# Token rows scaled on ScalarE, expert results brought to tokens by TensorE products, slots of a strip renumbered

**Trace summary.** How to read it: one execution, slowest core, us unless ns; L and a number is a source line. 1 busy time by engine, 2 the same in 40 slices (tenths; PEclk the granted TensorE clock), 3 DMA queues, 4 the chain that set the end, 5 groups by cost and what they waited for, 6 DMA issues and landing times.

```text
span 1099.8 us, 21130 instructions
## 1 busy us (share of the span) xinstructions
PE 1057.3 (96%) x9190; PEld 686.9 (62%) x9190; DVE 314.7 (29%) x579; ACT 308.3 (28%) x574; POOL 241.2 (22%) x334
## 2 busy tenths in 40 slices
PE   7999999999999998999999999999988999999875
PEld 7888888888899886564554554554623544554431
DVE  5785644444558754401000010010000010010012
ACT  7868644434486872000100000000000000000011
POOL 9986300000078744400201001001001001000000
PEclk9999999999999998999999999999999999999998
DMA  9652995534425785899999999999999999999994
GB/s 302 188 181 79 392 352 187 168 143 146 140 65 163 283 324 196 325 417 406 412 421 417 419 419 417 420 419 420 417 420 418 420 419 419 419 420 419 420 421 172
DMA packets 81407, 357.59 MB, mean 325 GB/s; under 512 B 10044, under 2 KB 24590, under 8 KB 47648
## 3 DMA queue, kind: packets, MB, share of 16 engines
q1 hardware_dynamic: 76480, 344.15, 79.3%
q0 software_dynamic: 4656, 11.78, 3.2%
q10 hardware_dynamic: 176, 0.27, 0.1%
HBM read 349.83 MB, written 7.47 MB: 325 GB/s over the span
## 4 chain that ended last, share of the span: by engine, by line
PE 77%; DMA 9%; SPq 8%; ACT 3%; DVE 2%; issue 1%; DVEq 0%
PE bank L2802 30%; PE bank L2840 10%; SPq L772 8%; DMA ring<-in_moe_w_gate_dram 5%; PE bank L2278 4%; PE bank L2279 4%; PE bank L2280 4%; DMA ring<-in_moe_w_down_dram 2%; PE bank L2834 2%; PE bank L2395 2%; PE bank L2397 2%; PE bank L2298 2%; PE bank L2396 2%; PE bank L2297 2%; PE bank L2296 2%; PE bank L2252 2%
## 5 line engine op out<-in xcount | busy, mean ns | idle before, releaser
L2802 PE MATMUL bank<-ring,spare 128*32 128x512 f32 (+5 forms) x2758 | 267.1, 465 | 8.3 <-DMA ring<-in_moe_w_up_dram 4.6
L2802 PEld LDWEIGHTS bank<-ring,spare 128*32 128x32 f32 (+1 forms) x2758 | 147.5, 114 | 113.7 <-issue 71.4
L1119 ACT ACTIVATE high<-ring 128x2048 fp32r<-128x2048 f32 (+2 forms) x62 | 116.9, 1892 | 68.7 <-PE bank L2280 41.9
L892 POOL TENSOR_TENSOR low<-ring,high 128x512 fp32r<-128x512 f32 (+1 forms) x67 | 84.7, 1296 | 196.2 <-ACT high L1119 194.9
L1601 DVE TENSOR_TENSOR low<-ring,high 128x2048 fp32r<-128x2048 f32 (+2 forms) x38 | 85.6, 2257 | 55.0 <-ACT high L1119 52.4
L2840 PE MATMUL bank<-ring,hidT 128*32 128x512 f32 (+1 forms) x1120 | 93.0, 486 | 0.0
L2139 DVE TENSOR_TENSOR act_out<-bank,act_out 128x512 f32<-128x512 f32 (+3 forms) x37 | 20.0, 571 | 248.7 <-PE bank L2802 248.3
L1088 POOL DMA_INDIRECT expert_rows<-yrows,pair_idx x5 | 5.2, 1031 | 389.2 <-ACT yrows L1490 389.2
L2121 DVE STREAM_TRANSPOSE spare<-back 128x768 f32<-128x768 f32 (+1 forms) x7 | 6.0, 863 | 250.1 <-DMA back<-token_rows,quad_idx 250.1
L2802 PE MATMUL bank<-low_raw,spare 128*32 128x512 f32 (+5 forms) x714 | 73.8, 473 | 2.0 <-DMA low_raw<-in_moe_w_up_dram 2.0
L1514 ACT ACTIVATE hidT<-bank 128x512 f32<-128x512 f32 (+1 forms) x29 | 14.7, 590 | 213.7 <-PE bank L2815 213.7
(11 more groups left out here) (470 smaller groups left out, 1590.1 us busy)
## 6 DMA issues: line engine op xcount, KB each, us to landing
ring<-in_moe_w_gate_dram SPq DMA_DIRECT2D x58, 1024.0 KB, 28.0
ring<-in_moe_w_down_dram SPq DMA_DIRECT2D x58, 1024.0 KB, 26.2
ring<-in_moe_w_up_dram SPq DMA_DIRECT2D x48, 1024.0 KB, 27.2
ring<-in_w_in_dram SPq DMA_DIRECT2D x36, 512.0 KB, 5.3
low_raw<-in_moe_w_up_dram SPq DMA_DIRECT2D x17, 1024.0 KB
low_raw<-in_moe_w_gate_dram SPq DMA_DIRECT2D x13, 1024.0 KB
raw_slots<-in_moe_w_up_dram SPq DMA_DIRECT2D x12, 1024.0 KB, 27.6
low_raw<-in_moe_w_down_dram SPq DMA_DIRECT2D x12, 1024.0 KB
```

What stands on the lines that cost most here:

```text
L892: last = pool.tensor_tensor(low[:, n % SPLIT, at], slot(n)[:, at], high[:, n % SPLIT, at].bitcast(F32), ALU.subtract)
L1119: act.activation(high[:, n % SPLIT, 0:width], slot(n)[:, 0:width], ACT.Copy).then_inc(s["high_ready"], 1)
L2802: last = pe.matmul(bank[b][lo:lo + rows, at:at + width], x[:, k, slots:slots + rows], w, start=k == 0 and opens, stop=k == KD - 1 and shuts)
```

**Old kernel.**

| what | us |
| --- | --- |
| time, median of 3 runs | 1100.06 (1100.06 to 1100.56) |
| the profiled execution's own time | 1101.64 |
| span of its profile | 1099.8 |
| first expert product (line 2802) starts at | 437.09 |
| table read back: issued, used, first gather issued, gathered rows turned | 450.5, 458.1, 467.8, 497.0 |
| results of jobs 0 to 6 leave PSUM at | 527.2, 586.0, 673.9, 761.7, 829.3, 921.4, 1009.2 |
| job 7's last down product ends at | 1088.4 |
| TensorE's waits for weights after 437 us, all before a matmul | about 20 in sum, longest 1.6 |

**Reference program.**

```python
def moe_ffn(u, router, w_gate, w_up, w_down):
    t = u.reshape(-1, D)                      # 256 x 1024
    logits = (t @ router).astype(jnp.float32)
    top_v, top_e = lax.top_k(logits, TOP_K)   # TOP_K = 2
    top_w = jax.nn.softmax(top_v, axis=-1)
    ...
    def expert_block(args):
        xe, e = args
        return swiglu(xe, w_gate[e], w_up[e], w_down[e])   # 1024 -> 2816 -> 1024

    yb = lax.map(expert_block, (xb, block_e)).reshape(rows, D)
    out = jnp.zeros_like(t).at[row_tok].add((yb * row_w[:, None]).astype(t.dtype))
    return out.reshape(B, S, D)

# in reference(), second layer:
u = rms_norm(h, norm2_g[l])
h = h + moe_ffn(u, moe_router[j], moe_w_gate[j], moe_w_up[j], moe_w_down[j])
return rms_norm(h, final_norm_g)
```

**Patch.** GpSimd no longer scales the token rows: ScalarE does, and issues their two transfers. The expert_rows tensor is gone, with its zeroing (four writes of 512 KB near 118 us), the indirect writes of the results and the four transfers back. Instead VectorE makes, for the results of job j-1, matrices of zeros and ones (slot by token), TensorE multiplies the rows of yrows by them between the down pieces 4 to 7 of job j (one turn after a half job, four turns after a big one, each turn four matmuls), into the four PSUM banks whose gate values are used up, and VectorE adds the four banks to h. The next job's gate products wait for that addition. Within a strip of 32 slots, neighbouring ranks now lie eight partitions apart, and the table is read back by 12 transfers of eight partitions each.

```diff
--- before.py
+++ after.py
 
         tokens_q = tokens_d.rearrange("r (q d) -> (r q) d", q=4)
         xrows_q = xrows[:, :].rearrange("p (j d) -> p j d", j=4)
-        rows_h = rows_d.rearrange("r (n d) -> (r n) d", n=2)
-        rows_q = rows_d.rearrange("r (n d) -> (r n) d", n=4)
+        ones_at = [part[:, 768:1024].rearrange("p (t n) -> p t n", t=TT) for part in (yrows, xrows)]
 
-        ZEROED, TABLED = 80, 112
-
-        SLOTTED = 80
+        ZEROED = 16
+
+        SLOTTED = 272
...
-        def scatters_before(j):
-
-            return before_of(j, lambda m: 1 if m in HALF_JOBS else 2)
+        def turns_of(j):
+
+            return 1 if j - 1 in HALF_JOBS else 4
+
+        def turns_before(j):
+
+            return sum(turns_of(m) for m in range(1, j))
 
+        def slots_of(ap):
+
+            return ap.rearrange("p (r a b) -> p r a b", a=4, b=8)
+
+        def ranks_of(ap):
+
+            return ap.rearrange("p (r b a) -> p r a b", b=8, a=4)
...
@@ -1000,34 +1000,14 @@
             last.then_inc(s["consts"], 1)
 
 
-            by_row = tokens_d.rearrange("(t p) (b c) -> t p b c", t=TT, c=P)
-            for t, turned in enumerate((xT, table)):
-                pool.wait_ge(s["h_ready"], 8 + 2 * t + 2)
-                pool.wait_ge(s["rstd_ready"], 6 + t + 1)
-                if t == 0:
-                    pool.wait_ge(s["piece_used"], MOE0)
-                else:
-                    pool.wait_ge(s["logit_mm"], TT)
-                quads = turned.rearrange("p (q b) (k c) -> p b q k c", b=2, c=32)
-                feats = h[:, t, :].rearrange("p (q c b k) -> p b q k c", q=4, c=32, b=2)
-                for b in range(2):
-                    chain.done(pool.tensor_scalar(quads[:, b], feats[:, b], rstd[:, t, 0:1], None, ALU.mult))
-                chain.wait()
-                pool.dma_start(by_row[t, :, :, :], turned).then_inc(s["rows_written"], 16)
             for q in range(4):
...
-            pool.wait_ge(s["rows_written"], TABLED)
+            pool.wait_ge(s["tokens_in"], ZEROED)
+            pool.wait_ge(s["tokens_written"], 16 * TT)
...
@@ -1036,15 +1016,19 @@
                 for k in range(2):
                     pool.indirect_dma_start(slots_d[:, :], bass.IndirectOffsetOnAxis(place[:, t, k:k + 1], 0), pairs[:, t, k, :], None,
                                             bounds_check=P * E - 1, oob_is_err=False).then_inc(s["tokens_in"], 16)
-            pool.wait_ge(s["tokens_in"], 16 * 2 * TT)
-            pool.dma_start(table[:, :, 0:4], slots_d.rearrange("(p e) c -> p e c", e=E)[:, :, 0:4]).then_inc(s["tokens_in"], 16)
+            pool.wait_ge(s["tokens_in"], ZEROED + 16 * 2 * TT)
+            by_rank = slots_d.rearrange("(r b a e) c -> r a b e c", r=4, b=8, a=4)
+            for r in range(3):
+                for a in range(4):
+                    at = 32 * r + 8 * a
+                    pool.dma_start(table[at:at + 8, :, 0:4], by_rank[r, a, :, :, 0:4]).then_inc(s["tokens_in"], 16)
             pool.wait_ge(s["tokens_in"], SLOTTED)
             chain.done(pool.tensor_scalar(by_slot[:, 0, :], table[:, :, 2], -4.0, float(4 * S), ALU.mult, ALU.add))
-            chain.done(pool.tensor_scalar(by_slot[:, 1, :], table[:, :, 1], -4.0, float(8 * S), ALU.mult, ALU.add))
...
@@ -1077,34 +1057,8 @@
                     pool.indirect_dma_start(xrows_q[:, r, :], None, tokens_q[:, :], bass.IndirectOffsetOnAxis(quad_idx[:, r, n:n + 1], 0),
                                             bounds_check=4 * S - 1, oob_is_err=False).then_inc(s["tokens_in"], 16)
 
-            def scatter_rows(n):
-
-                if n - 1 in HALF_JOBS:
-                    pool.wait_ge(s["row_ready"], results_before(n))
-                    pool.indirect_dma_start(rows_h[:, :], bass.IndirectOffsetOnAxis(twin_idx[:, n - 1:n], 0), yrows[:, 0:512], None,
-                                            bounds_check=4 * S - 1, oob_is_err=False).then_inc(s["rows_written"], 16)
-                    return
-                pool.wait_ge(s["row_ready"], results_before(n - 1) + 1)
-                pool.indirect_dma_start(rows_h[:, :], bass.IndirectOffsetOnAxis(pair_idx[:, n - 1:n], 0), yrows[:, 0:512], None,
-                                        bounds_check=4 * S - 1, oob_is_err=False).then_inc(s["rows_written"], 16)
-                pool.wait_ge(s["row_ready"], results_before(n))
-                pool.indirect_dma_start(rows_q[:, :], bass.IndirectOffsetOnAxis(last_idx[:, n - 1:n], 0), yrows[:, 512:768], None,
-                                        bounds_check=8 * S - 1, oob_is_err=False).then_inc(s["rows_written"], 16)
-
             for n in range(1, E):
                 gather_rows(n)
-                scatter_rows(n)
-
-            by_tile = rows_d.rearrange("(t p k) d -> t p k d", t=TT, k=2)
-            for i in range(2 * TT):
-                if i == 0:
-                    pool.wait_ge(s["rows_written"], TABLED + 16 * scatters_before(E - 1))
-
-                    pool.wait_ge(s["xT_tr"], E - 1)
-                else:
-
-                    pool.wait_ge(s["h_ready"], 12 + i)
-                pool.dma_start(back[:, :], by_tile[i // 2, :, i % 2, :]).then_inc(s["back_in"], 16)
 
...
@@ -1469,6 +1423,21 @@
             u32_out(1)
             tile_rstd(1, 2, norm_sq[:, :])
 
+            by_row = tokens_d.rearrange("(t p) (b c) -> t p b c", t=TT, c=P)
+            for t, turned in enumerate((xT, table)):
+                act.wait_ge(s["h_ready"], 8 + 2 * t + 2)
+                act.wait_ge(s["rstd_ready"], 6 + t + 1)
+                if t == 0:
+                    act.wait_ge(s["piece_used"], MOE0)
+                else:
+                    act.wait_ge(s["logit_mm"], TT)
+                quads = turned.rearrange("p (q b) (k c) -> p b q k c", b=2, c=32)
+                feats = h[:, t, :].rearrange("p (q c b k) -> p b q k c", q=4, c=32, b=2)
+                for b in range(2):
+                    chain.done(act.activation(quads[:, b], feats[:, b], ACT.Copy, scale=rstd[:, t, 0:1]))
+                chain.wait()
+                act.dma_start(by_row[t, :, :, :], turned).then_inc(s["tokens_written"], 16)
+
             act.wait_ge(s["over_ready"], 1)
             for t in range(TT):
...
@@ -1479,7 +1448,8 @@
 
                 j = n - 1
                 act.wait_ge(s["places_ready"], 2)
-                act.wait_ge(s["rows_written"], TABLED + 16 * scatters_before(j))
+                if j:
...
@@ -1960,7 +1930,7 @@
             chain.wait()
             dve.wait_ge(s["rstd_ready"], 6 + TT)
             for t in range(TT):
-                last = dve.tensor_scalar(sel[:, t, 0:96], iota[:, 0:96], keys[:, t, 0:1], rstd[:, t, 0:1], ALU.is_equal, ALU.mult)
+                last = dve.tensor_scalar(slots_of(sel[:, t, 0:96]), ranks_of(iota[:, 0:96]), keys[:, t, 0:1], rstd[:, t, 0:1], ALU.is_equal, ALU.mult)
             last.then_inc(s["sel_ready"], 1)
...
             def finish(n):
 
-                dve.wait_ge(s["h_ready"], 12 + 2 * TT)
                 dve.wait_ge(s["piece_used"], N_FFN * n + MOE0)
                 dve.tensor_scalar(yrows[64:P, 0:512], bank[ACC_BANKS[0]][64:P, :], wslot[64:P, :], None, ALU.mult).then_inc(s["yl_ready"], 1)
                 for i, (t, half) in enumerate(LAST_ORDER):
...
-            def add_back(i):
-
-                dve.wait_ge(s["back_in"], 16 * (i + 1))
-                dve.tensor_tensor(h[:, i // 2, :], back[:, :], h[:, i // 2, :], ALU.add).then_inc(s["h_ready"], 1)
+            def slot_tokens(j):
+
+                if j > 1:
+                    dve.wait_ge(s["scat_ready"], turns_before(j))
+                else:
+                    dve.wait_ge(s["places_ready"], 2)
+                tokens = [twin_t] if j - 1 in HALF_JOBS else [pair_part[:, 0, :], by_part[:, 2, 1, :]]
+                for ones_, token in zip(ones_at, tokens):
+                    for t in range(TT):
+                        last = dve.tensor_scalar(ones_[:, t, :], iota[:, :], token[:, j - 1:j], float(-P * t), ALU.subtract, ALU.is_equal)
+                last.then_inc(s["ones_ready"], 1)
+
+            def add_rows(j):
+
+                dve.wait_ge(s["tokens_written"], 16 * TT)
+                dve.wait_ge(s["scat_ready"], turns_before(j + 1))
+                for t in range(TT):
+                    for n_half in range(2):
+                        at = slice(n_half * 512, n_half * 512 + 512)
+                        last = dve.tensor_tensor(h[:, t, at], bank[SCATTER_BANKS[2 * t + n_half]][:, :], h[:, t, at], ALU.add)
...
                     tokens_turned(j + 1)
+                    slot_tokens(j)
                 for b in range(5):
                     gated(j, b, 4)
-                if j == 0:
+                if j:
+                    add_rows(j)
+                else:
                     tokens_turned(1)
 
...
@@ -2174,13 +2163,14 @@
                     tokens_out(j)
                     dve.wait_ge(s["xT_tr"], j)
                     x_out(x_of(j), P)
-                elif kind == "last":
```

(87 more changed lines are left out.)

**Forecast.** The weight stream was taken to bound the kernel from job 0 to the end. Transfers back 5.0, result rows 4.4 and earlier start 3.5 made 12.9 us less: 1087.0 us forecast, range 1083.5 to 1093.0.

**After the run.** The kernel now needs 1.2% less time.

The changed kernel takes 1086.65 us (1086.12 to 1087.13, 4 runs), against 1100.06 us before: 13.4 us less, ratio 0.9876, 95% interval 0.9862 to 0.9891. The forecast was 1087.0 us. The profiled execution took 1086.73 us with a span of 1085.0 us; that of before had taken 1101.64 us with 1099.8 us, so the two traces lie 14.8 us apart, a little more than the medians.

A forecast was written before the change was run, and what follows sets the result against it.

The forecast's parts named there:

- The bound before the change: From job 0 to the end the weight stream bounds the kernel; in job 7 TensorE waits 0.53 us per piece.
- The bytes: Weight stream: four transfers back, 2.1 MB, 5.0 us; result rows of jobs 0 to 6, 1.85 MB, 4.4 us less.
- The start: Chain to job 0's selection: VectorE cast and one-hot, 2.04 and 1.88 us beside GpSimd's scaling, shorten; 3.5 us less.
- would move with the start: Weight stream at job 0: out of free buffers, it moves with the earlier start, taken as 3.5 us.
- TensorE's added work: 22 turns on TensorE: 2.6 us per big job's results, 1.7 us per half job's, some 16 us, ending before the weights.
- The strongest rival: 32-row products run one after another, 10 us per big job's results; TensorE bounds jobs 5 to 7; about 1102 us; slower 0.05.
- The room: End of job 7: TensorE could have ended at 1068 where it ended at 1088.4, so the turns fit.
- The table and the numbering: Table read in 12 issues of 1 us puts the gather 11 us later; rows were turned 30 us before job 1's need.

**Why the prediction was right, and where a step of it was wrong.**

**The main cause.** The time fell by 13.4 us, for two reasons that the runs show and one part of 2.6 us that they leave open. The expert products start earlier, because GpSimd no longer scales the token rows while VectorE works out the routing: with the scaling and its two transfers alone put back on GpSimd the kernel took 1091.29 us, 4.6 us more than the changed kernel's 1086.65 us. And the weight stream, which had set the end, carries 3.95 MB of expert results less: the kernel before with only these bytes taken out took 1091.69 us, 8.4 us less than 1100.06 us. With the transfers gone altogether, the scaling still on GpSimd and TensorE's new products cut to 8 columns, the kernel took 1089.08 us, 11.0 us less than before; the 2.6 us between 8.4 and 11.0 no run explains. TensorE's products that took the transfers' place cost it some 24 us, nearly all of it in time in which it had waited for weights; with these products cut to 8 columns the changed kernel took 1084.47 us, so 2.2 us of the 24 are in the result. Together: 4.6 + 8.4 + 2.6 (open) - 2.2 = 13.4 us.

**The bound before the change** was said to be the stream, from job 0 on, with TensorE waiting in job 7. Right. A busy TensorE at 95.00 of 95.00 us in the middle of the stage was no sign against it, as DMA stood at full share beside it; the end of the stage told them apart: there TensorE stood idle for an eighth to a quarter of each 4 us while weights still came.

**The bytes.** Forecast 5.0 us for the four transfers back and 4.4 us for about 1.85 MB of result rows, 9.4 us together. The software queue shows 3.95 MB gone from the stage, as counted, and the run with only these bytes out of the kernel gave 8.4 us. Right in mechanism; for the bytes alone 1 us too high, and 1.6 us too low against the 11.0 us that the transfers were worth with all that hung on them.

**The start.** Forecast 3.5 us from a cast and a one-hot that took 2.04 and 1.88 us beside GpSimd's scaling. They fell to 0.17 and 0.18 us, which is 3.6 us; with the scaling back on GpSimd they took 1.99 and 1.92 us again. The start moved by 4.6 us between the traces of before and after, and by 4.2 us between the changed kernel and the one with the scaling put back; the other 0.4 us lie ahead of the scaling. The first tile's cast, overlooked, was 0.8 us longer (0.94 against 0.17), but only 0.3 us of it reached the second tile's cast, which starts at 422.31 us in the changed kernel and at 422.60 us with the scaling on GpSimd. In the time the scaling was worth 4.6 us. Right in mechanism, 1.1 us too small. The Trainium skill, "SBUF — State Buffer", section "SBUF: two separate sides", says that VectorE and GpSimd share a pair of ports as an exclusive lock: a GpSimd instruction and a VectorE instruction of some kinds (in a two-port mode, or with two inputs from SBUF) exclude each other, and the one that comes later stands still for the whole instruction of the other. The trace agrees in the price: each of the two long VectorE instructions of the second tile lasted close to one of GpSimd's two (4.15 us for both), and ScalarE's scaling left them at 0.17 and 0.18 us. It doesn't show the lock's order: before, each long VectorE instruction ends 0.7 to 0.9 us ahead of the GpSimd record that it overlaps (421.64 us against 422.50 us for the first), and GpSimd's spans in a profile are rough.

The forecast also said that the stream, out of free buffers, would move with the start. Right: with TensorE's added products cut to 8 columns, where the stream sets the end, the scaling on GpSimd still cost 4.6 us (1089.08 against 1084.47 us).

**TensorE's added work: the step that failed.** The forecast took 2.6 us for the four turns that bring in the results of a big job (up to 96 slots) and 1.7 us for the one turn of a half job (up to 64; a turn is four products that bring result rows to tokens, between two down pieces), 16 us in all, and held that TensorE would still end before the weights. Measured from job to job they cost 4.0 and 2.1 us, 24 us in all. Two things were left out. A turn of four 512-column products on 32 rows takes 1.07 us and one of 256 columns 0.64 us (3.4 us for four turns), not 0.87 and 0.43 us; and the down piece behind a turn takes 0.13 us more than one in an unbroken row (1.87 against 1.74 us from its start to the next), four times over. In jobs 5 to 7, where the forecast's prices come to 1.7 + 2.6 + 2.6 = 6.9 us, the turns took 10 us. So TensorE doesn't end before the weights: in the changed kernel it never waits for a piece after 432 us, and it has become the bound, 2.2 us behind the stream. That the sum came out was in part luck: against the forecast the start was worth 1.1 us more and the transfers 1.6 us more, and TensorE took back 2.2 us that had been put at nothing, so 12.9 us forecast became 13.4 us. (1100.06 less 12.9 us is 1087.2 us; the forecast put down 1087.0 us.)

The strongest rival in the forecast was that the 32-row products run one after another, at 10 us for each big job's results and 1102 us in all. It fell: the row groups do run beside each other. One after another, four such products would need four times 0.87 us (half of the 1.74 us of a down piece, whose four products run in pairs), and they took 1.07 us, 3.3 times less. The Trainium skill, "TensorE: Matmul & The Clock Gate", section "Measured speedup vs the span model", gives 3.07 times for four row groups of 32 with 512 columns; this trace is near it.

**The room.** The forecast saw 20 us between TensorE's possible end and its real one in job 7, and job 7 had indeed lost 20.6 us. From job to job the room was 33.9 us (9.0 in job 4, 4.3 in job 5, 20.6 in job 7), while the list of waits held 21 us. But the stream became shorter too, so the room shrank as it was filled: from the first expert product to the last results of job 7 the changed kernel took 641.6 us, and with the added products cut to 8 columns, waiting for the stream again, 639.6 us.

**The table and the numbering.** Reading the slot table in 12 transfers, with the slots of a strip renumbered, was forecast as without effect, since the rows came 30 us before they were needed. Right: with the old numbering and one transfer the kernel took 1086.64 us, and with TensorE's added products cut to 8 columns as well 1084.49 us, against 1084.47 us with only these cut. The 12 transfers took 6.8 us to issue, not 12 us, and the first gather came 6.7 us later than with one transfer, not the 11 us forecast.

**Left open.** 2.6 of the 13.4 us have no cause: they lie between two kernels that share start and bytes (1091.69 and 1089.08 us), of which the slower one still issued indirect writes that moved nothing. Its weights, the same 344.15 MB, kept the DMA engines busy 4 us longer; what slowed them no run separates.

**What to carry to other kernels.**

Where the weight stream sets the end and TensorE has gaps, moving traffic out of the stream into products pays up to the point where TensorE has no gap left; get that room from the time of equal jobs with and without waits, not from the list of waits, and take off what the stream itself gains. Price short products in their place: with the restart of what follows them, and by a record of the same shape if there is one. And when an instruction of a few elements takes microseconds, look at what GpSimd does at that moment: here 4.6 us came from moving elementwise work to a ScalarE that stood idle.

**What the runs showed of the hardware that was not expected.**

- A wait for weights is charged at less than it costs: paced by the stream, down pieces followed each other at 2.47 us with 0.53 us of wait listed, where in an unbroken row they follow at 1.74 us, so 0.73 us were lost. The list of waits held 21 us of 33.9 us lost.
- A product cut to a 64th of its columns isn't a 64th of its time: a turn of four products with 8 columns still took 0.40 us, against 1.07 us with 512.
- The end of a stream is not sharp: DMA ran at full share until near 1060 us and then drained for some 10 us at 0.57, 0.48 and 0.16 of its share, with the last pieces landing in that time. Before the change it did the same from 1076 us on.
